# Attention stage of a hybrid backbone: a second buffer of probabilities, and a longer lag of transposes and value products behind the scores

**Trace summary.** How to read it: one execution, slowest core, us unless ns; L and a number is a source line. 1 busy time by engine, 2 the same in 40 slices (tenths; PEclk the granted TensorE clock), 3 DMA queues, 4 the chain that set the end, 5 groups by cost and what they waited for, 6 DMA issues and landing times. The chain is left out here.

```text
span 3638.5 us, 52310 instructions
## 1 busy us (share of the span) xinstructions
PE 3290.5 (90%) x20402; PEld 3129.1 (86%) x20402; DVE 1854.6 (51%) x2724; ACT 1054.2 (29%) x1639; POOL 1219.0 (34%) x1025
## 2 busy tenths in 40 slices
PE   3985589799999999779999999999798999999996
PEld 2982369799999999769889889989797999999995
DVE  8757664643444334745765675676544222222227
ACT  3226450311111111244544444445403111111110
POOL 2213101421211112246656765665623121121111
PEclk8997799999999999889999999999899999999998
DMA  4530101211211112123231231322220111111111
GB/s 170 183 111 9 60 2 47 82 69 65 93 64 65 64 64 88 75 53 68 69 73 43 76 75 36 74 69 60 71 99 29 41 42 47 42 41 41 42 46 70
DMA packets 103603, 238.14 MB, mean 65 GB/s; under 512 B 8108, under 2 KB 61132, under 8 KB 100428
## 3 DMA queue, kind: packets, MB, share of 16 engines
q1 hardware_dynamic: 103372, 234.82, 20.9%
HBM read 217.54 MB, written 17.26 MB: 65 GB/s over the span
## 5 line engine op out<-in xcount | busy, mean ns | idle before, releaser
L55 PE MATMUL psum<-h_high,panel_high 128*128 128x384 f32 x3624 | 1241.3, 343 | 85.3 <-DVE h_low L533 62.0
L56 PE MATMUL psum<-h_low,panel_high 128*128 128x384 f32 x3624 | 1220.2, 337 | 0.0
L57 PE MATMUL psum<-h_high,panel_low 128*128 128x384 f32 x3624 | 1219.8, 337 | 0.0
L187 POOL TENSOR_TENSOR panel_low<-panel_raw,panel_high 128x1024 fp32r<-128x1024 f32 x165 | 407.9, 2472 | 1702.7 <-ACT panel_high L182 1657.4
L55 PEld LDWEIGHTS psum<-h_high,panel_high 128*128 128x128 f32 x3624 | 687.1, 190 | 128.7 <-issue 97.8
L56 PEld LDWEIGHTS psum<-h_low,panel_high 128*128 128x128 f32 x3624 | 687.8, 190 | 0.0
L57 PEld LDWEIGHTS psum<-h_high,panel_low 128*128 128x128 f32 x3624 | 686.8, 190 | 0.0
L885 DVE TENSOR_TENSOR ffn_product<-ffn_silu_gate,psum 128x1152 f32<-128x1152 f32 x44 | 59.6, 1354 | 714.3 <-PE psum L57 713.0
L182 ACT ACTIVATE panel_high<-panel_raw 128x1024 fp32r<-128x1024 f32 x195 | 205.2, 1052 | 670.4 <-PE psum L57 560.2
L55 PE MATMUL psum<-ffn_mid_high,panel_high 128*128 128x384 f32 x1056 | 355.0, 336 | 11.9 <-DVE x L688 8.8
L57 PE MATMUL psum<-ffn_mid_high,panel_low 128*128 128x384 f32 x1056 | 353.6, 335 | 0.0
(11 more groups left out here) (348 smaller groups left out, 4711.5 us busy)
## 6 DMA issues: line engine op xcount, KB each, us to landing
panel_raw<-in_stream SPq DMA_DIRECT2D x197, 512.0 KB, 3.3
ffn_mod_panels<-in_wmod SPq DMA_DIRECT2D x24, 1024.0 KB, 7.0
dn_rep<-blocks_spill SPq DMA_DIRECT2D x16, 1152.0 KB, 7.7
in_mod_panels<-in_wmod SPq DMA_DIRECT2D x16, 1024.0 KB, 5.5
dn_qg<-rows_spill SPq DMA_DIRECT2D x16, 576.0 KB, 15.6
first_mod_panels<-in_wmod SPq DMA_DIRECT2D x8, 1024.0 KB, 13.9
x<-in_x SPq DMA_DIRECT2D x3, 1536.0 KB, 14.4
x<-in_x SPq DMA_DIRECT2D x1, 4608.0 KB, 15.9
```

Source lines behind the costliest of these rows:

```text
L55: pe.matmul(out, wh, xh, start=first, stop=False)
L56: pe.matmul(out, wh, xl, start=False, stop=False)
L57: return pe.matmul(out, wl, xh, start=False, stop=last)
L187: pool.tensor_tensor(self.wl[buf][:], self.raw[buf][:], self.wh[buf][:].bitcast(F32), ALU.subtract).then_inc(self.split_low.sem, 1)
```

**Starting point.**

- median of 3 runs: 3643.35 us (3642.59 to 3650.73)
- the profiled execution: 3640.27 us, span 3638.5 us
- TensorE matmul, weight load: 90%, 86% of the span
- VectorE, ScalarE, GpSimd: 51%, 29%, 34% of the span
- mean granted TensorE clock: 0.956
- attention stage in the trace: about 403 to 546.7 us
- granted clock from 440 to 520 us: 1.00

**Computes.**

```python
def block(args):                       # latent tokens; the prompt is the same with its own k, v alone
    n, q_n = args
    ...
    s_w = jnp.einsum('bikgd,bjkd->bkgij', q_n, k_n).astype(jnp.float32) * scale
    s_w = jnp.where(valid, s_w, NEG)
    s_c = jnp.einsum('bikgd,bckd->bkgic', q_n, ctx_k).astype(jnp.float32) * scale
    m = jnp.maximum(jnp.maximum(jnp.max(s_w, axis=-1, keepdims=True), jnp.max(s_c, axis=-1, keepdims=True)), sk)
    p_w = jnp.exp(s_w - m)
    p_c = jnp.exp(s_c - m)
    den = jnp.sum(p_w, axis=-1, keepdims=True) + jnp.sum(p_c, axis=-1, keepdims=True) + jnp.exp(sk - m)
    return (jnp.einsum('bkgij,bjkd->bikgd', (p_w / den).astype(v.dtype), v_n)
            + jnp.einsum('bkgic,bckd->bikgd', (p_c / den).astype(v.dtype), ctx_v))
```

**Patch.**

`prob` becomes two buffers, taken in turn. All engines go through one list of 36 steps over all blocks, with no drain behind block 0. TensorE's order in a step becomes scores of step n, transposes of step n-2, value products of step n-3; ScalarE copies the transposes of step n-2 before the exponentials of step n; VectorE takes the maximum of step n, then copies the transposes of step n-2. Spreading, normalising and the split of the output into a high and a low part follow at fixed distances.

```diff
-    prob = sb("prob", [P, 2, 512])
+    prob = [sb(f"prob{i}", [P, 2, 512]) for i in range(2)]
...
-        def blocks(eng, run, finish):
-            run(0, 0, None, True)
-            finish(0, 0, True)
-            run(1, 1, None, False)
-            for i in range(2, BLOCKS):
-                run(i, i % 2, i - 1, False)
-            finish(BLOCKS - 1, (BLOCKS - 1) % 2, False)
+        def step_of(n):
+            return (n // 4, n % 4) if 0 <= n < 4 * BLOCKS else (None, None)
+        STEPS = 4 * BLOCKS + 5
...
 # TensorE
-            def run(i, par, prev, prompt):
-                for c in range(4):
-                    scores(i, par, c, prompt)
-                    if c >= 1:
-                        turn(i, c - 1, prompt)
-                    elif prev is not None:
-                        turn(prev, 3, prompt)
-                    if c >= 2:
-                        weigh(i, c - 2, prompt)
-                    elif prev is not None:
-                        weigh(prev, c + 2, prompt)
-                        if c == 1:
-                            spread(prev)
...
+            for n in range(STEPS):
+                i, c = step_of(n)
+                if i is not None:
+                    scores(i, i % 2, c, i == 0)
+                i, c = step_of(n - 2)
+                if i is not None:
+                    turn(i, c)
+                i, c = step_of(n - 3)
+                if i is not None:
+                    weigh(i, c, i == 0)
+                    if c == 3:
+                        spread(i)
...
 # ScalarE
-                wait(act, pt_full, 4 * i + c)
+                wait(act, pt_full, 4 * i + (c - 1))
...
+            for n in range(STEPS):
+                i, c = step_of(n - 2)
+                if i is not None:
+                    copy_t(i, c)
+                i, c = step_of(n)
+                if i is not None:
+                    exps(i, c)
+                i, c = step_of(n - 3)
+                if c == 3:
+                    copy_r(i)
+                i, c = step_of(n - 4)
+                if c == 3:
+                    high(i)
...
 # VectorE
+            for n in range(STEPS):
+                i, c = step_of(n)
+                if i is not None:
+                    largest(i, c, i - 1 if i else None)
+                elif n == 4 * BLOCKS:
+                    dve.wait_ge(p_ready, 8 * BLOCKS)
+                    dve.wait_ge(es_ready, BLOCKS)
+                    denominators(BLOCKS - 1)
+                i, c = step_of(n - 2)
+                if i is not None:
+                    copy_t(i, c)
+                i, c = step_of(n - 3)
+                if c == 3:
+                    normalise(i)
+                i, c = step_of(n - 5)
+                if c == 3:
+                    low(i)
```

More of the change, by code:

```diff
@@ L1365, in scores, with turn @@
                 mm.then_inc(s_full, 1)
-            def turn(i, c, prompt):
+            def turn(i, c):
                 pe.wait_ge(p_ready, 8 * i + (2 * c + 2))
@@ L1372, in turn @@
                     for k in range(chunks_of(i)):
-                        mm = pe.transpose(psum[:, 4 + h, k * P:(k + 1) * P], prob[:, h, k * P:(k + 1) * P],
+                        mm = pe.transpose(psum[:, 4 + h, k * P:(k + 1) * P], prob[c % 2][:, h, k * P:(k + 1) * P],
                                           s.ident[:])
@@ L1433, in _, with exps @@
         def _(act):
-            def exps(i, c, prompt):
+            def exps(i, c):
                 wide = P * chunks_of(i)
                 act.wait_ge(negm_ready, 4 * i + (c + 1))
-                wait(act, pt_full, 4 * i + c)
+                wait(act, pt_full, 4 * i + (c - 1))
                 for h in range(2):
                     j = 2 * c + h
-                    act.activation(prob[:, h, 0:wide], psum[:, 2 * (c % 2) + h, 0:wide], ACT.Exp,
+                    act.activation(prob[c % 2][:, h, 0:wide], psum[:, 2 * (c % 2) + h, 0:wide], ACT.Exp,
                                    bias=negm[:, j:j + 1], scale=scale, accum_out=rows[:, j:j + 1]
@@ L1444, in exps, with copy_t @@
                     act.activation(es[:], es[:], ACT.Exp).then_inc(es_ready, 1)
-            def copy_t(i, c, prompt):
+            def copy_t(i, c):
                 wide = P * chunks_of(i)
@@ L1490, in _, with largest @@
             dve.wait_ge(nsink_ready, 1)
-            def largest(i, c, prompt, prev=None):
+            def largest(i, c, prev=None):
                 wide = P * chunks_of(i)
```

**After the run.** The edit saved 0.59% of the run time.

| | before | changed |
|---|---|---|
| median of 6 runs | 3642.97 us (3638.56 to 3650.73) | 3621.2 us (3614.39 to 3627.58) |
| ratio to before | | 0.9941 (95%: 0.9928 to 0.9953) |
| the profiled execution's span | 3638.5 us | 3612.6 us |

What follows compares the result with a forecast made beforehand. The prediction took TensorE, with gaps, to bound the attention stage. Six full blocks (11.4 us), the start (2.5) and the shorter last block (1), less 1 in the tail, made 14 us: forecast 3630 us, range 3624 to 3638.

Steps and rivals of the forecast that it cites:

- The bound and the size of the middle: Attention stage, six full blocks: TensorE bounds; a block falls from 16.09 to 14.2 us, 1.9 us less, 11.4 us in all.
- the term for the start, "I count 2.5": Start of the attention stage: the prompt block no longer drains, where transposes stood idle for 2.70 us; 2.5 us gained.
- The end: Last block and tail of the attention stage: 1 us gained by the shorter last block, 1 lost in the longer tail.
- The reason given for the middle: Middle blocks: transposes wait for maximum, exponentials and ScalarE's copy; a step between these links and copying first remove the stalls.
- The way to the other side: Attention steps, above all spreading the denominators: one bank pair and fixed ScalarE and VectorE orders make new waits; slower, chance 0.06.
- such a case, 3655 us: Attention stage: a stall of 0.6 us in each of 36 steps beyond today's would end near 3655 us.

**Why the forecast of 3630 us was too high, point by point.**

The main cause of the gain is that TensorE, which bounds the stage, waits far less and works less at half clock: the 24 middle steps fell from 94.8 to 83.4 us, 11.5 us, by waits alone but for some 0.5 us of moved work, and the start fell from 26.3 to 17.2 us, 9.1 us, of which some 3.7 are the clock; the end of the stage adds 1.2. The sum, 21.7 us, is the size of the difference of the medians, 21.8. That they agree to 0.1 us is chance: the interval of the ratio is 9 us wide, and outside the stage the two profiled executions differ by 4.2 us.

**The bound and the size of the middle were right.** The forecast read from one step without a stall that a block would cost four steps of 3.30 us and 0.97 us of spreading, and put the middle at 11.4 us; it gained 11.5, in steps of 3.30 us and 0.87 us of spreading. The closeness is in part luck: from block to block the gain was 1.7 to 2.3 us, and the block that was read, of 16.09 us, has a step of 4.97 us where most blocks have 4.76.

**The step that failed is the term for the start, "I count 2.5".** The start gained 9.1 us. The forecast priced the missing drain, the finishing of block 0 before block 1, by its visible stall of 2.70 us alone. Put back into the changed kernel, the drain made the start 6.1 us longer; taken out of the kernel before, it made it 5.2 us shorter. What was left out is the clock. The granted clock fell behind the stall to 0.52 from 422 to 427 us, the lower of the two levels of 1.2 and 2.4 GHz for nearly all of that time. When the stall was filled with transposes of the identity, whose result nobody reads, the clock stayed at 1.00 and the following work took 6.92 instead of 8.70 us. Over the whole start the clock costs more than that, since it also rose later with the drain (at about 416.5 us; 413.1 in the changed kernel): without the drain the kernel before did the work of its start in 17.14 instead of 20.86 us of busy time, 3.7 us less (mean granted clock 0.76 instead of 0.62), while its idle time fell by only 1.45 us. The clock was in the forecast's reach. The six transposes right behind the stall took 1.54 us; this is the row of six of the same shape two steps later in the same kernel:

```profile
427.93 0.82 PE L1373 MATMUL psum<-ident,att_prob 128*128 128x128 f32 x6
```

The Trainium skill ("TensorE: Matmul & The Clock Gate", Part 1) says that the default state is throttled and activity releases the throttle, with the two levels of 1.2 and 2.4 GHz; the trace agrees, with 1.54 us and 0.82 to 0.84 us for six transposes of one shape.

The other 3.9 us of the start's gain are the difference between the kernel before without its drain (21.09 us) and the changed one (17.17 us). Of these, 2.35 us are waits of TensorE for ScalarE that are gone (3.95 us idle, then 1.60), and 1.57 us are only moved: with the longer lag 18 matmuls, one set of transposes and one of value products, are done after the first scores of block 2 instead of before.

**The end was a little undersized.** One us gained in the short last block and one lost in the tail were forecast to cancel; the end gained 1.2 us, with the moved work of start and middle, some 2 us (an estimate), in it.

**The reason given for the middle holds in part.** The forecast named the right wait, transposes held by ScalarE's copy behind the exponentials, and named two cures, a longer lag and ScalarE copying before it exponentiates, without saying which carries the gain. It did not name VectorE's order. Runs that took the parts apart, each by the length of the 24 middle steps:

| kernel | middle, us |
|---|---|
| before | 94.8 |
| before, second buffer alone | 94.7 |
| before, ScalarE copying first, alone | 91.3 |
| before, ScalarE copying first, VectorE's low part later, no drain | 86.4 |
| changed, ScalarE's old order | 91.8 |
| changed, one buffer | 119.6 |
| changed | 83.4 |

The orders on ScalarE and VectorE give 8.5 of the 11.5 us with one buffer and the old lags; taking out the drain alone left the middle at 94.9. ScalarE's order alone gives 3.5, because it uncovers a wait on VectorE: it wrote the low part of one block's output, waiting 1.52 us for ScalarE, ahead of the maximum that the next block needed. The longer lag with its second buffer gives the last 3.0 us (0.5 of them moved work); with VectorE's new order but ScalarE's old one, lag and buffer also give 3.0. The Trainium skill (the same page, section "Architectural detail: the array is 16× 32×32, not 1× 128×128") says that ScalarE and VectorE are strict FIFO; the trace of the kernel with ScalarE's order alone agrees, with a maximum of scores ready at 458.9 us that began at 459.89, behind the low part.

**The way to the other side did not come in the changed kernel.** New waits by the fixed orders were named as the danger, in the step that spreads the denominators above all; in the middle the profile shows TensorE busy for all of the 83.35 us. The danger was real. With the second buffer alone taken out of the changed kernel, the first value products behind the spreading waited 2.90 us in each of six blocks, steps grew to 4.2 us and once in a block to 6.3 to 7.2 us, and the kernel became 0.9% slower than before. The price that the forecast gave to such a case, 3655 us, does not follow from its own terms: 36 stalls of 0.6 us beyond 3643 us make 3665.

**What stays open.** The whole time of the changed kernel with the drain put back (ratio 0.9938, 0.9922 to 0.9955) equals that of the changed kernel, though its stage is 6.1 us longer in the trace. In the changed kernel and six others the ratio is within 0.001 of what the length of the stage alone gives; in this one it is 0.002 lower, and why is not shown. VectorE's later low part was not timed by itself, nor was a longer lag in the kernel with both orders as a step of its own. Of the start each kernel has one trace, and three kernels with the drain and the old lags differ by up to 1.5 us there, so the parts of the 9.1 us may be off by as much.

**What to carry to other kernels.**

Where engines run their work in program order, first ask what stands ahead of the instruction that the bounding engine waits for; an exchange of two instructions can give most of what a deeper pipeline gives, and a deeper pipeline without its buffers can cost more than it brings. Price a drain of TensorE by its stall and by all rows that it leaves at half clock, not by the stall alone. Price a stall by the length of the step with and without it, not by the idle time that the profile shows. Judge a change of one stage by the length of that stage in the trace, cut at the same instructions, beside the whole time.

**What the runs showed of the hardware.**

A stall of TensorE of 2.70 us in the kernel before was followed by rows at half clock for some 6 us (from 420.79 to 426.95 us), after the clock had risen at about 416.5 us; with the same stretch filled with transposes of the identity it did not fall. Stalls of 2.86 us (drain put back) and 2.25 us (second buffer alone) behind the first scores of block 1 were followed by half clock too. In the changed kernel, with no stall there, the clock rose at about 413.1 us and stayed to the end of the stage. Stalls of one length need not end alike: of the six of 2.90 us in the changed kernel with one buffer, five were followed by a mean clock of 0.50 to 0.64 over 4 to 5 us, and one, at 466.5 us, by 1.00.

The part of the program outside the stage (span less stage), the same code in all ten profiles, took from 3489.0 us (drain put back) to 3504.8 us (stall filled); the kernel before had 3495.0 and the changed one 3490.8. That spread of 16 us is larger than most of the parts measured here. So several ratios cannot tell gains of 2 to 6 us from nothing, while the length of the stage does.
